# The series of the time steps' logarithm, made by VectorE four slots further on

**Trace summary.** How to read it: one execution, slowest core, us unless ns; L and a number is a source line. 1 busy time by engine, 2 the same in 40 slices (tenths; PEclk the granted TensorE clock), 3 DMA queues, 4 the chain that set the end, 5 groups by cost and what they waited for, 6 DMA issues and landing times.

```text
span 926.6 us, 12892 instructions
## 1 busy us (share of the span) xinstructions
PE 920.4 (99%) x5136; PEld 791.5 (85%) x5136; DVE 661.1 (71%) x970; ACT 531.1 (57%) x753; POOL 59.5 (6%) x59
## 2 busy tenths in 40 slices
PE   9999999999999999999999999999999999999998
PEld 7988999988888888888888888888888898888886
DVE  6679989878888655788775556767865768876333
ACT  7457787697874733665554335767654356554330
POOL 1000001013331000000004300000000000000000
PEclk9999999999999999999999999999999999999999
DMA  8943334452226475555557854544356445455541
GB/s 308 371 150 125 102 127 162 166 196 92 91 95 247 171 285 179 182 181 184 191 197 218 238 204 179 182 182 137 126 197 214 166 140 202 182 187 222 187 175 46
DMA packets 25277, 166.49 MB, mean 180 GB/s; under 512 B 2987, under 2 KB 3115, under 8 KB 6913
## 3 DMA queue, kind: packets, MB, share of 16 engines
q1 hardware_dynamic: 22464, 156.12, 47.1%
q0 software_dynamic: 2752, 9.54, 3.3%
HBM read 164.57 MB, written 1.08 MB: 179 GB/s over the span
## 4 chain that ended last, share of the span: by engine, by line
PE 95%; DVE 3%; DMA 0%; ACT 0%; issue 0%; SPq 0%; DVEq 0%; ACTq 0%
PE ps L406 57%; PE ps L591 14%; PE ps L596 7%; PE ps L522 2%; PE ps L883 1%; PE ps L812 1%; PE ps L827 1%; PE ps L903 1%; PE ps L929 1%; PE ps L676 1%; PE ps L529 1%; PE ps L892 1%; PE ps L837 1%; DVE conv_acc L1810 1%; DVE gates L1949 1%; DVE gates L1946 1%
## 5 line engine op out<-in xcount | busy, mean ns | idle before, releaser
L1551 DVE TENSOR_TENSOR w_lo<-raw,w_hi 128x2048 fp32r<-128x2048 f32 (+1 forms) x144 | 332.8, 2316 | 177.0 <-ACT w_hi L1117 177.0
L1117 ACT ACTIVATE w_hi<-raw 128x2048 fp32r<-128x2048 f32 (+1 forms) x144 | 274.0, 1906 | 180.7 <-PE ps L406 150.4
L406 PE MATMUL ps<-w_hi,ht 128*128 128x512 f32 (+1 forms) x576 | 183.2, 390 | 0.0
L591 PE MATMUL ps<-ht,w_hi 128*128 128x512 f32 x576 | 142.5, 393 | 0.0
L406 PEld LDWEIGHTS ps<-w_hi,ht 128*128 128x128 f32 x576 | 107.6, 188 | 22.2 <-issue 1.0
L591 PEld LDWEIGHTS ps<-ht,w_hi 128*128 128x128 f32 x576 | 104.4, 188 | 20.9 <-issue 1.5
L406 PE MATMUL ps<-w_lo,ht 128*128 128x512 f32 (+1 forms) x288 | 111.0, 385 | 0.0
L406 PE MATMUL ps<-ht,w_hi 128*128 128x256 f32 x544 | 100.9, 286 | 0.0
L406 PE MATMUL ps<-w_hi,ff_hi 128*128 128x512 f32 x256 | 99.7, 389 | 0.0
L406 PE MATMUL ps<-w_lo,ff_hi 128*128 128x512 f32 x256 | 99.6, 389 | 0.0
L406 PE MATMUL ps<-w_hi,ff_lo 128*128 128x512 f32 x256 | 99.6, 389 | 0.0
(11 more groups left out here) (311 smaller groups left out, 1209.6 us busy)
## 6 DMA issues: line engine op xcount, KB each, us to landing
raw<-in_w_stream SPq DMA_DIRECT2D x143, 1024.0 KB, 4.8
bias<-rel_scratch POOLq DMA_DIRECT2D x1, 3072.0 KB, 21.8
bias<-in_rpb POOLq DMA_DIRECT2D x16, 128.0 KB, 8.7
raw<-in_w_kv SPq DMA_DIRECT2D x2, 864.0 KB, 8.6
x_first<-in_x_in SPq DMA_DIRECT2D x2, 512.0 KB, 4.0
raw<-in_w_stream SPq DMA_DIRECT2D x2, 512.0 KB, 6.3
gates<-in_gate_bias POOLq DMA_DIRECT2D x4, 256.0 KB, 5.8
gates<-in_gate_bias POOLq DMA_DIRECT2D x2, 512.0 KB, 9.3
```

What stands on the lines that cost most here:

```text
L406: ins = pe.matmul(o, still, moving, start=first and n == 0, stop=last and n == 2, skip_group_check=True)
L591: pe.matmul(ps[:, bank_of(i), :], hi[:, cols(kt, i)], ht[:, :, 4 * part + kt, :], start=opens and kt == 0, stop=False, skip_group_check=True)
L1117: act.activation(split_home(s)[0][:, 0:width(s)], raw[s % RAW_RING][:, 0:width(s)], ACT.Copy).then_inc(hi_ready, 1)
L1551: dve.tensor_tensor(lo[:, 0:width(s)], raw[s % RAW_RING][:, 0:width(s)], hi[:, 0:width(s)].bitcast(F32), ALU.subtract).then_inc(lo_ready, 1)
```

**Old kernel.**

- time, median of 3 runs: 928.25 us (928.16 to 928.32)
- profiled execution: time, span: 928.36 us, 926.6 us
- TensorE matmuls busy: 920.4 us, 99%
- VectorE busy: 661.1 us, 71%
- ScalarE busy: 531.1 us, 57%
- chain of waits, TensorE's share: 95%
- chain of waits, VectorE's share: 3%
- TensorE busy, 104 to 118 us: 14.00 of 14.00 us
- TensorE busy, 118 to 124 us: 5.82 of 6.00 us
- VectorE busy, 118 to 130 us: 11.93 of 12.00 us
- VectorE busy, 130 to 136 us: 4.01 of 6.00 us
- granted TensorE clock: 1.00 in every stretch

**Task.**

```python
dt = jax.nn.softplus(dt_raw + dt_bias)            # (B, S, 2, G, R)
a_dt = dt * a
a_cs = jnp.cumsum(a_dt, axis=-1)
xdt = x * dt[..., None]
decay = segsum_exp(a_dt)                          # exp(a_cs[l] - a_cs[s]), s <= l
y_diag = jnp.einsum('bcgls,bcgrls,bcsgrp->bclgrp', cb, decay, xdt)
```

**Patch.** The first part of the series (the multiplication and three steps) is issued in VectorE's slot 15, and no longer in slot 11. The second part (four steps, and the two that end in `ndt`) is issued in slot 16, and no longer in slot 12. In slot 16 it stands just ahead of the copies that widen the tables, and the copy of `ndt` now waits for `ndt`'s own semaphore.

```diff
                 if s == 8:
                     log_ratio()
-                if s == 11:
+                if s == 15:
                     log_series(range(LOG1P_TERMS, LOG1P_TERMS // 2, -1))
-                if s == 12:
+                if s == 16:
                     log_series(range(LOG1P_TERMS // 2, 0, -1))
                     minus_log()
@@
                     dve.memset(ndt_wide[:, :, 0:2, :], 0.0)
+                    dve.wait_ge(ndt_ready, 1)
                     dve.tensor_copy(ndt_wide[:, :, 2:4, :], ndt[:, :, :].rearrange("p c (d h) -> p (c d) h", d=2)
                                     .unsqueeze(2).to_broadcast([P, 4, 2, HEADS])).then_inc(adt_wide_ready, 1)
```

**Forecast.** The prediction took TensorE to bound the kernel, busy 920.4 of 926.6 us. Overlapping waits for bank and tables cost 0.9 us in all, none regained: 928.25 + 0.9 = 929.1 us, 8 times in 10 between 928.2 and 929.9.

**Effect.** About level: a run takes 0.15% more time than it did.

| | before | after |
|---|---|---|
| time, median of 22 runs each | 928.36 us (928.16 to 929.52) | 929.64 us (929.41 to 933.07) |
| ratio | | 1.0015, 95% interval 1.0009 to 1.0021 |
| profiled execution: time, span | 928.36 us, 926.6 us | 930.50 us, 928.7 us |
| TensorE busy, 118 to 136 us | 17.82 of 18.00 us | 17.45 of 18.00 us |
| TensorE busy, 136 to 141 us | 5.00 of 5.00 us | 4.56 of 5.00 us |

A forecast was written before the change was run, and what follows sets the result against it.

The forecast's parts named there:

- No change beyond 0.2%, and on the slower side: Whole kernel: 929.1 us, 0.9 us or 0.1% slower; chance of staying within 0.2% 0.88.
- Nothing gained in slots 11 and 12: Slots 11 and 12: steps leaving bring nothing, as TensorE's transposes release VectorE's full stretch; otherwise a gain of at most 0.2 us.
- The moment of the tables: Widened tables, after the moved steps in VectorE's slot 16: ready at 137.06 us instead of 134.01, 3.05 us later.
- The two waits overlap: TensorE's waits for the bank, about 0.4 us, and the tables overlap; the tables set the end, 0.8 to 0.9 us.
- the bank's wait: Second four transposes: low part of attention output ends 1.2 us later, about 129.1; TensorE waits about 0.4 us.
- TensorE's side of the wait: Tables' matmuls: TensorE reached them at 136.24 us, so its 2.2 us of slack falls short by 0.8 us.
- The slower way, 931.3 us: Late tables and splits also hold ScalarE and transfers, whole 3.05 us reach TensorE; chance of slower by over 0.2% 0.09.

**Why the prediction was right, and where its sum was too small.**

**Main cause.** Ten small VectorE steps, 3.08 us together, were moved from slots 11 and 12 to slots 15 and 16, ahead of the tables (the widened copies made from `ndt` and its companion `adt`) that TensorE needs at the end of slot 17. The tables had been ready 2.07 us early (134.01 against TensorE's start at 136.08). Now they came 3.08 us later, and TensorE lost 1.23 us by the trace; the medians differ by 1.28 us (928.36 to 929.64 us, ratio 1.0015). With all ten steps in slot 16 the kernel took 929.73 us and lost 1.25 us up to the tables by the trace, in this one wait. With six of the ten in slot 16 the tables were ready at 136.22, 0.22 us ahead of TensorE's start, no time was lost there (0.02 us by the trace), and the kernel took 928.47 us against 928.38.

**No change beyond 0.2%, and on the slower side: right.** 929.1 us were forecast, with a range of 928.2 to 929.9; 929.64 us were measured. Of the distance, 0.11 us is the kernel before: the forecast started from 928.25 us (three runs), and 22 runs gave 928.36.

**Nothing gained in slots 11 and 12: right.** The prediction said that VectorE's full stretch starts with TensorE's transposes at 103.42 us and not with its own earlier work. From the score matmuls at 56 us to the transposes at 103 or 104 us TensorE took 47.19 us in both kernels. VectorE only idled longer in front of the next softmax: 1.53 us at 104.9, where it had been 0.91 us. With the steps left in slots 11 and 12 and computed once more in 15 and 16, TensorE lost 1.25 us up to the tables, as much as without them there.

**The moment of the tables: right.** 137.06 us were forecast; 137.70 were seen, in an execution that ran 0.61 us late before any of this began, so 137.09.

**The two waits overlap: right.** VectorE's low part of the attention output frees the PSUM bank that the second four of eight transposes write, and TensorE waited for that bank first. The prediction let the tables set the end and did not add this wait. With the bank's wait taken out (all steps in slot 16) the sum stayed 1.25 us. The bank's wait alone, made by a second computation of four steps in slot 15, cost 0.57 us by the trace and 0.53 us in the time; 0.4 us had been put on it. Its own size was too small in the same way as that of the tables: by TensorE's timeline the second four transposes would have started at about 128.62 (an estimate: 128.22 and half of the 0.80 us that the eight took), not at 128.7, the low part was ready at 129.74 - 0.61 = 129.13, and TensorE started 0.06 us behind it.

**What was mis-sized: TensorE's side of the wait.** The prediction set 137.06 against 136.24 and got 0.8 to 0.9 us, where 1.23 were lost. Three things are missing in it:

- The 136.24 came from the chain of waits, in which a piece starts when the one before it has ended. TensorE's timeline has the first matmul of the tables start at 136.08, as it overlaps the end of the one before. That is 0.16 us of slack that was not there.
- From the end of the last table copy to the first matmul it took 137.85 - 137.70 = 0.15 us. The prediction took it as zero.
- The matmuls of the tables took 139.62 - 137.85 = 1.77 us after the stop, and 137.78 - 136.08 = 1.70 us when TensorE came to them in full flow: 0.07 us.

With the tables at 137.09 in place of 137.06, the sum is 137.09 - 136.24 + 0.16 + 0.15 + 0.07 = 1.23 us. The profile's idle times of 0.36 and 0.44 us, 0.80 together, understate the loss as well, since a matmul's recorded span runs on into the gap. The last weight matmul ahead of the tables started at 137.12 us and is recorded with 0.28 us, although the two before it took 0.24 us from start to start, 0.12 us each. By the Trainium skill, page "Perfetto Trace Analysis", section "Per-instruction lifecycle: what the profiler-reported window actually captures", the profiler estimates the end of a TensorE instruction from its size and a delay for reading SBUF, and does not observe it. The trace agrees as far as it goes: with the bank's wait made alone, TensorE lost 0.57 us from start to start where the idle time gives 0.36 us.

**The slower way, 931.3 us, did not come.** It needed the whole 3.05 us to reach TensorE through ScalarE and the transfers. VectorE's idle time before its next low part shrank from 4.31 to 1.23 us, which took up the 3.08 us, and TensorE's work behind the tables took 785.88 us, 785.58 before. The 0.30 us between them are one step at 314 us, where TensorE waited for a remainder of the weights (`w_lo`) that was late by way of the gate bias's transfer. Whether the late tables have a part in that is not shown: a kernel that computed the series a second time in slots 15 and 16 lost as much at the tables, and its same step took 0.79 us, 1.03 us before and 1.31 us in the changed kernel.

**What to carry to other kernels.**

Before work is moved on an engine that is not the bottleneck, list what the bottleneck waits for behind the new place, and for each of these the slack: its start in the bottleneck's timeline less the moment at which the result is ready. The busy share doesn't tell it. Six steps more cost nothing here and ten cost 1.25 us up to the tables, with VectorE equally busy between 118 and 136 us (17.76 and 17.66 of 18 us; the ten steps end behind that stretch, at 136.4 us). Where the same work makes two deadlines late one behind the other, their losses did not add here: 1.23 us with both missed, 1.25 us with the later one alone. Read a loss from start to start of TensorE's matmuls. At the tables it was about 0.2 us more than the slack that was missing (1.23 us for 137.09 - 136.08 = 1.01 us).

**What the runs showed of the hardware.**

A stop of TensorE cost more than the idle time the profile prints: 0.57 us for 0.36 us where it waited for the bank alone, and 1.25 us for 1.00 us where all steps stood in slot 16. The part not printed is close to constant over quite different waits: 0.21 us, 0.25 us, and in the changed kernel's wait for the tables 1.23 - 0.58 - 0.44 = 0.21 us. The handover from the end of a VectorE copy to the start of TensorE's matmul was 0.15 us at each of these waits for the tables (137.70 to 137.85 in the changed kernel, 137.20 to 137.35 with all steps in slot 16, 137.04 to 137.19 with the series computed again). At the wait for the bank, where TensorE writes what VectorE has read, it was 0.06 us (129.74 to 129.80 in the changed kernel).

The step at 314 us, where a remainder of the weights waits on the gate bias's transfer, took 0.79 to 1.31 us from start to start in six traces. In five of the six, less what it took above 0.79 us, TensorE's work behind the tables comes to between 785.34 and 785.39 us, and in the sixth, with the series computed again, to 785.43. Executions of nearly the same program thus differ by up to 0.5 us at a single step.
